# Copies on ScalarE and a scatter moved forward, and products on constant tables that nobody reads added to TensorE

### What does this kernel compute?

```python
def reference(x, ...):
    for layer in range(DEPTH):                      # DEPTH = 2
        if layer % 2 == 0:
            mix = attention_mixer(x, ...)
        else:
            mix = gdn_mixer(x, ...)
        x = layer_norm(DEEPNORM_ALPHA * x + mix, mix_ln_g[layer], mix_ln_b[layer])
        ffn = moe_ffn(x, router_w, router_bias, moe_w1[layer], moe_w3[layer], moe_w2[layer])
        x = layer_norm(DEEPNORM_ALPHA * x + ffn, ffn_ln_g[layer], ffn_ln_b[layer])
    return x

# moe_ffn: sigmoid router, group-limited top 2 of 32 experts, then for the tokens xb of expert e
hb = jax.nn.silu(xb @ w1[e]) * (xb @ w3[e])
y = hb @ w2[e]
```

### Which lines change?

On ScalarE the copies of the first two pieces of the transposed x, made so far after both inverse roots of a mixer's norm, are made between the root of t = 0 and that of t = 1. On TensorE the scatter of the last-but-one expert's result is issued between the last expert's w1 and w3 products. At four places TensorE runs products of the identity with 384 columns of a constant table, written to PSUM bank 7 and read by nobody: three after the logits of t = 0 and two after the first three residuals (in each layer's router), two before the last expert's w3 products (in each layer), and nine at the start of the delta layer. In all these are 3 + 2 + 2 in layer 0 and 3 + 2 + 2 + 9 in layer 1.

```diff
--- before.py
+++ after.py
@@ -690,6 +690,11 @@
         @block.tensor
         def _(pe):
             mm, transpose = nc.tensor.matmul, nc.tensor.transpose
+
+            def unread(n):
+
+                for _ in range(n):
+                    mm(psum[7][:, 0:3 * P], ident, const[:, 0:3 * P], start=True, stop=True)
 
             def att_ready(u):
                 pe.wait_ge(slot_full[slot_att(u)], 16 * ATT_FILL[u])
@@ -862,6 +867,8 @@
                         last = mm(psum[5 + 2 * t][q * NE:(q + 1) * NE, 0:P], rw[:, j], xT[:, j, t * P:(t + 1) * P],
                                   start=(j < TILES), stop=(j >= TILES), tile_position=(0, q * NE))
                     last.then_inc(lgT_ps, 1)
+                    if t == 0:
+                        unread(3)
                 for t in range(NT):
                     pe.wait_ge(lgT_sb, NT * layer + t + 1)
                     last = mm(psum[6][:, t * NE:(t + 1) * NE], lgT[:, t], k("stack"), start=True, stop=True)
@@ -872,6 +879,7 @@
 
                 for h in range(3):
                     residual(h)
+                unread(2)
                 pe.wait_ge(a_sb, layer + 1)
                 r = psum[6]
                 mm(r[:, 0:NE], upper_b[:], both_b[:, 0], start=True, stop=True)
@@ -926,6 +934,10 @@
                         pe.wait_ge(s.gpt, n + (2 + s.g))
 
                         for m in range(2):
+                            if m and ends_here:
+                                scatter(s, (b - 1) % GROUP, n + 1)
+                                if piece:
+                                    unread(2)
                             pe.wait_ge(*filled[m])
                             for j in range(DJ):
                                 for h in range(TILES):
@@ -933,7 +945,8 @@
                                               slot_tile(slots[m])[:, j, h * FH:(h + 1) * FH],
                                               start=(j == 0), stop=(j == DJ - 1), tile_position=(0, h * CAP))
                             last.then_inc((s.w1_used, s.h_ps)[m], 1)
-                        scatter(s, (b - 1) % GROUP, n + 1)
+                        if not ends_here:
+                            scatter(s, (b - 1) % GROUP, n + 1)
                         pe.wait_ge(s.hm, n + (1 + s.e))
                         for g in range(TILES):
                             for h in range(TILES):
@@ -998,6 +1011,7 @@
                 transpose(psum[7][:, 0:P], cw_in, ident).then_inc(cw_ps, 1)
 
             def gdn():
+                unread(9)
                 transpose_x(2, 0)
                 conv_weights()
                 transpose_x(2, 1)
@@ -1296,9 +1310,21 @@
             def copy(o, i, **kw):
                 return do(o, i, ACT.Copy, **kw)
 
+            def evacuate_xT(n, bs=range(3)):
+                for b in bs:
+                    t, q = b // 2, b % 2
+                    act.wait_ge(xT_ps, 4 * n + b + 1)
+                    copy(xT[:, 4 * q:4 * q + 4, t * P:(t + 1) * P],
+                         psum[xT_bank(n, b)][:].rearrange("p (j t) -> p j t", j=4)).then_inc(xT_sb, 1)
+                    if n == 2 and b == 1:
+                        act.wait_ge(cw_ps, 1)
+                        copy(cw, psum[7][:, 0:P]).then_inc(cw_sb, 1)
+
             def inverse_root(n):
 
                 for t in range(NT):
+                    if n % 2 == 0 and t:
+                        evacuate_xT(n + 1, range(2))
                     var, r, w, half = (spread[:, t, i:i + 1] for i in range(4))
                     act.wait_ge(var_sb, 2 * (2 * n + t + 1))
                     act.wait_ge(init, 2)
@@ -1311,16 +1337,6 @@
                         act.wait_ge(rstd_sb, 2 * n + 1)
                         act.wait_ge(y_sb, 2 * n + 1)
                         copy(y[:, 0], y[:, 0], scale=r).then_inc(y_unit, 1)
-
-            def evacuate_xT(n):
-                for b in range(3):
-                    t, q = b // 2, b % 2
-                    act.wait_ge(xT_ps, 4 * n + b + 1)
-                    copy(xT[:, 4 * q:4 * q + 4, t * P:(t + 1) * P],
-                         psum[xT_bank(n, b)][:].rearrange("p (j t) -> p j t", j=4)).then_inc(xT_sb, 1)
-                    if n == 2 and b == 1:
-                        act.wait_ge(cw_ps, 1)
-                        copy(cw, psum[7][:, 0:P]).then_inc(cw_sb, 1)
 
             def attention():
                 evacuate_xT(0)
@@ -1368,7 +1384,7 @@
                         evacuate_qkT(2 + (s - 3) // 4, (s - 3) // 2 % 2)
 
             def moe(layer):
-                evacuate_xT(1 + 2 * layer)
+                evacuate_xT(1 + 2 * layer, (2,))
                 for t in range(NT):
                     act.wait_ge(lgT_ps, NT * layer + t + 1)
                     copy(lgT[:, t], psum[5 + 2 * t][:, 0:P]).then_inc(lgT_sb, 1)
```

### What did one profiled run look like?

The page is one execution under the profiler, slowest core; times in us unless marked ns, Lnnn a source line. Parts: engine busy times, 40 slices in busy tenths (PEclk is TensorE's granted clock), DMA queues, the critical chain, the costliest instruction groups (busy, mean ns, idle before and its releaser), DMA issues.

```text
span 1341.4 us, 38043 instructions
## 1 busy us (share of the span) xinstructions
PE 1121.8 (84%) x16887; PEld 718.7 (54%) x16887; DVE 399.5 (30%) x1109; ACT 235.4 (18%) x618; POOL 17.6 (1%) x30
## 2 busy tenths in 40 slices
PE   8999799867767778859999999978996777787785
PEld 4454456544445445548887558435554544454553
DVE  2254622111111111234469735051221111111113
ACT  1134211101000101124533115011110000010012
POOL 0000000000000000020000000000000000000000
PEclk9999899999999999989999999999999989999998
DMA  9934799999999999993335316779999999999996
GB/s 351 397 127 162 308 416 429 428 429 428 428 428 428 428 428 428 425 396 134 109 118 172 125 65 226 298 303 388 428 429 429 428 427 429 430 428 427 427 426 248
DMA packets 56146, 461.43 MB, mean 344 GB/s; under 512 B 3984, under 2 KB 4416, under 8 KB 31760
## 3 DMA queue, kind: packets, MB, share of 16 engines
q1 hardware_dynamic: 55248, 458.01, 82.8%
q0 software_dynamic: 832, 2.46, 0.5%
HBM read 459.41 MB, written 1.05 MB: 343 GB/s over the span
## 4 chain that ended last, share of the span: by engine, by line
PE 49%; DMA 45%; DVE 2%; ACT 2%; issue 1%; POOLq 0%; POOL 0%; SPq 0%; DVEq 0%; ACTq 0%
DMA ring<-in_moe_w 42%; PE bank L932 8%; PE bank L1044 8%; PE bank L749 6%; PE bank L1120 4%; PE bank L1267 4%; DMA arena<-in_moe_w 3%; PE bank L890 3%; PE bank L955 3%; PE bank L800 2%; PE bank L913 2%; PE bank L941 1%; PE bank L1223 1%; PE bank L714 1%; ACT arena L1297 1%
## 5 line engine op out<-in xcount | busy, mean ns | idle before, releaser
L932 PE MATMUL bank<-ring,arena 128*32 128x128 f32 x4544 | 151.7, 291 | 106.3 <-DMA ring<-in_moe_w 96.0
L932 PEld LDWEIGHTS bank<-ring,arena 128*32 128x32 f32 x4544 | 133.1, 117 | 121.3 <-DMA ring<-in_moe_w 85.9
L932 PE MATMUL bank<-arena 128*32 128x128 f32 x3520 | 112.6, 283 | 64.1 <-DMA arena<-in_moe_w 43.5
L932 PEld LDWEIGHTS bank<-arena 128*32 128x32 f32 x3520 | 98.8, 114 | 76.1 <-DMA arena<-in_moe_w 49.6
L1297 ACT ACTIVATE arena<-bank 128x256 f32<-128x256 f32 (+4 forms) x179 | 75.8, 425 | 340.1 <-PE bank L903 137.1
L890 PE MATMUL bank<-x,pick 128*32 128x256 f32 x1024 | 131.2, 636 | 0.4 <-DVEq L1770 0.4
L1825 DVE SCALAR_TENSOR_TENSOR gated<-gated,bank 128x128 f32<-128x128 f32 x64 | 18.4, 288 | 353.1 <-ACT gated L1385 353.1
L1044 PE MATMUL bank<-xy,ring 128*128 128x256 f32 x512 | 114.1, 380 | 0.0
L1044 PEld LDWEIGHTS bank<-xy,ring 128*128 128x128 f32 x512 | 95.8, 190 | 13.7 <-issue 1.2
L955 PE MATMUL bank<-ring,hT 128*32 128x256 f32 x1632 | 98.8, 382 | 0.4 <-ACT hT L1297 0.4
L1385 ACT ACTIVATE gated<-bank 128x128 f32<-128x128 f32 x64 | 17.8, 278 | 415.4 <-PE bank L932 415.4
(11 more groups left out here) (247 smaller groups left out, 1013.7 us busy)
## 6 DMA issues: line engine op xcount, KB each, us to landing
ring<-in_moe_w SPq DMA_DIRECT2D x121, 2048.0 KB, 40.6
arena<-in_moe_w SPq DMA_DIRECT2D x65, 2048.0 KB, 40.4
ring<-in_gdn_w_in SPq DMA_DIRECT2D x12, 2048.0 KB, 9.7
ring<-in_ab_w_in SPq DMA_DIRECT2D x5, 2048.0 KB, 20.5
ring<-in_gdn_w_out SPq DMA_DIRECT2D x4, 2048.0 KB, 8.7
held<-in_moe_w SPq DMA_DIRECT2D x2, 2048.0 KB, 21.5
ring<-in_ab_w_out SPq DMA_DIRECT2D x2, 2048.0 KB, 25.8
xy<-in_moe_w SPq DMA_DIRECT2D x2, 2048.0 KB, 14.3
```

The lines of the kernel that those rows point to most:

```text
L932: last = mm(psum[5][h * CAP:(h + 1) * CAP, m * FH:(m + 1) * FH], xeT[:, j], slot_tile(slots[m])[:, j, h * FH:(h + 1) * FH], start=(j == 0) ...
```

### What were the times without the change?

| | before |
|---|---|
| median of 3 (lowest to highest) | 1340.95 us (1340.9 to 1342.15) |
| the profiled execution's own time | 1343.32 us |
| its span | 1341.4 us |
| mean granted TensorE clock | 0.968 |
| PE busy | 1121.8 us, 84% |
| DVE busy | 399.5 us, 30% |
| ACT busy | 235.4 us, 18% |
| mean DMA rate | 344 GB/s |

### What happened to the run time?

New time over old: 1.002, so close to no change.

| | before | changed |
|---|---|---|
| median (lowest to highest) | 1342.04 us (1340.72 to 1344.09), 12 runs | 1344.81 us (1341.82 to 1347.33), 12 runs |
| the profiled execution's own time | 1343.32 us | 1342.58 us |
| its span | 1341.4 us | 1340.8 us |

The ratio is 1.002, with a 95% interval of 1.0013 to 1.0027: slower by about 2.8 us. The traces are therefore read for places and for what single stretches took, and the timed runs for the total.

The account below looks back on a forecast made before the run. The weight stream was taken as the bound once the preloaded slots are used up. Routers 3.2, last experts 3.0 and delta layer's start 0.5 made 6.7 us off 1340.95: 1334.2 us, between 1330.5 and 1338.0.

Parts of the forecast that it names:

- the nine products at the start of the delta layer: Start of the delta layer: nine products partly cover the 7.60 us wait, counted as 0.5 of a possible 1.1 us.
- 0.3 us for a product: Start of the delta layer: each of the nine products was taken to last 0.3 us.
- the fallen clock: Start of the delta layer: the clock has probably fallen again despite the products, so 0.5 of 1.1 us was counted.
- The routers: Each layer's router: early copies start transposes 0.8 us earlier, near full speed worth another 0.8; 1.6 us per layer.
- one for one: Expert stage: bringing the first expert forward, up to about 2.3 us per layer, moves the whole weight stream and its end.
- The last experts: Last expert, both layers: scatter and two products fill the wait before w3, saving 1.5 us each, 3.0 in all.
- moving the scatter alone saves nothing: Last expert: the scatter moved by itself gains nothing, since it used to cover the gate's wait.
- the routers' 3.2 us: Routers of both layers: early copies and transposes near full speed, 1.6 us per layer, 3.2 in all.
- My strongest counter-case: Clock stays low, half-speed constant products delay work about 1 us at five places, less early copies' gain: 1344.4 us; slower 0.04.

### Why was the prediction wrong?

I forecast 6.7 us less and the kernel took 2.8 us more (1344.81 us against 1342.04; ratio 1.002, interval 1.0013 to 1.0027).

**Main cause: the nine products at the start of the delta layer.** I had counted them as a small gain (0.5 us), since TensorE waited 7.60 us for x there. The wait was real, but most of it was not open to these products. They stand behind TensorE's branch on the token count: TensorE waits for the count, loads it into a register and jumps over the code for experts with more than 32 tokens. The profile of the changed kernel shows that the first of the nine starts 6.17 us after the last scatter ("issue", a wait for no other engine). By then x is 1.4 us from ready, and the nine take 7.65 us. The transposes start 6.1 us after x is ready, and the projections 4.4 us later than before, counted from the scatter. Without the nine the kernel took 1339.42 us instead of 1344.81; put alone into the kernel before they made it 1346.26 instead of 1342.17. So they cost 4.1 to 5.4 us, more than the whole measured loss of 2.8.

The step that failed is twofold. First, a row that says "7.60 <-POOL x" names what ended the wait last; it doesn't say that TensorE could have run something else during it. Another hold, 6 us long, lay hidden under the longer one and came out only when there was work to run. Second, the size of a product was wrong: I took 0.3 us for a product of 384 float32 columns, which no row shows for a whole product; it is about what half a product takes. A row of the router before had shown the size, three residual products of 512 columns, in six records:

```profile
153.50 2.82 PE L871 MATMUL bank<-x,const 128*128 128x512 f32 x6
```

That is 0.94 us each, or 0.7 for 384 columns. Measured are 0.73 us per product in the router's row of three and 0.67 in a row of nine at full clock (6.07 us, with the nine ahead of the branch). At half clock it is 1.28 us: in the changed kernel the weight loads of the nine, two to a product, start 0.64 us apart until 595.05. With 0.3 us each the nine would have been a harmless 2.7 us; they took 7.65. I had also feared the fallen clock, and it was low here, 0.50 from 590 to 595 us, the 1.2 GHz level. But it isn't what made the loss: it lengthened the nine by 1.6 us over the 6.07, and the full clock behind them gave 1.6 us back. At full clock throughout they would still have ended 4.7 us after x.

**What the 6 us are.** With the loads of the delta layer held back, so that the DMA share was 0.05 instead of 1.06, they shrank to 3.03 us. With four products ahead of the branch and one behind it, that one still started 6.16 us after the scatter, so the wait runs while TensorE works on what is already issued. With all nine ahead of the branch the nine ran at full clock, the transposes followed x with 1.16 us instead of 1.97, and the kernel took 1338.11 us, 0.9971 of before (0.996 to 0.9981). The wait thus belongs to the place behind the branch, and about half of it goes with the full DMA engines. The Trainium skill, page "Runtime: NRT & Kernel Launch", section "Instruction fetch mechanics", says that a taken branch to code outside the engine's current window makes it fetch that code by DMA before it goes on. By that rule the traces agree: the wait depends on the DMA load and overlaps with issued products. The DMA view adds that in the four traces with products behind the branch two packets of the instruction queues, close together, fall into the wait. In the changed kernel they lie at 589.6 and 590.0 us, and with the loads held back they come at once behind the scatter, which ends at 586.18:

```profile
q8 instruction: 1, 0.02, 11.5%
q14 instruction: 1, 0.01, 3.6%
...
q8 instruction: 1, 0.02, 12.2%
q14 instruction: 1, 0.01, 5.5%
```

(The first two lines are the changed kernel from 589.5 to 590.1 us, the others the kernel with the loads held back from 586.5 to 587.0.) From the second packet to the first product behind the branch it is 2.4 us in both, and 2.6 us with the nine alone and with four ahead and one behind. So what the full DMA engines add lies ahead of these packets. That the wait is the fetch itself is still not shown: the view doesn't name the engine a packet is for, no run moved the code, and no run parted the branch from the wait for the count and the register load ahead of it. ScalarE does the same three things and went on after 0.64 us.

**The routers: right at the first expert, not at the stream's end.** I said that the early copies and a kept clock bring the first expert forward by 1.6 us in each layer, and that this moves the weight stream one for one while its gap lasts. From the first transposes to the first expert's w1 it was 20.60 and became 18.80 us; in layer 1 it went from 20.58 to 19.05 us. The DMA gap behind the first expert, 2.3 us before, closed to shares of 0.77 and 0.94. But what counts is when the last expert's w3 products start, as they come last in the stream but for w2. In layer 0, from the first transposes on, it was 435.37 us in the kernel before and 434.52 with the nine alone, which changes nothing here. It was 434.74 in the changed kernel and from 433.84 to 435.78 in the five other kernels with the reorderings, 434.8 in the mean of the six. No gain near 1.8 us can be seen there. In layer 1 it was 434.49 and 434.20 without the reorderings, and 432.68 to 433.91 with them, some 1.2 us less. So the step that failed here is "one for one": not all of what the first expert gained came out at the end of the stream, and in layer 0 none that stands out from the scatter of the traces. Why is open.

**The last experts: right in size, wrong in what earned it.** I priced a clock kept through the wait for w3 at 1.5 us in each layer, to be had by the scatter and two unread products, and said that moving the scatter alone saves nothing. In the changed kernel's trace the w3 products took 1.96 and 2.29 us instead of 3.45. In the kernel before with the nine added, where nothing differed at this place, they took 2.48 and 2.84 us, but there the half clock fell on the scatter behind them instead (2.09 and 1.88 us, not 1.15):

```profile
579.54 2.48 PE L937 MATMUL bank<-arena 128*32 128x128 f32 x64 [2.61 <-DMA arena<-in_moe_w]
581.95 2.09 PE L918 MATMUL bank<-const,arena 32*128 32x256 f32 x16
...
1324.02 2.84 PE L937 MATMUL bank<-ring,arena 128*32 128x128 f32 x64 [2.69 <-DMA ring<-in_moe_w]
1326.80 1.88 PE L918 MATMUL bank<-const,arena 32*128 32x256 f32 x16
```

From the start of w3 to the transposes of the gated activations it was 4.50 and 4.43 us in layer 0 in these two kernels, and 4.50 and 4.58 in layer 1. With the scatter moved it was 3.0 us in layer 0 in every trace, and 2.99 to 3.61 in layer 1. That is 1.5 and 0.9 to 1.5 us saved. The failed step is the other one: with both reorderings and no unread product at all it was 3.00 and 2.99 us, the w3 products took 1.95 us in both layers, and the kernel 1340.06 us. The scatter itself fills the wait enough to hold the clock there, at no cost, as TensorE still waits 1.04 us for VectorE ahead of those transposes. The two unread products added nothing that can be seen.

**The sum.** All but the nine gave 2.75 us (0.9981, interval 0.9972 to 0.9991), not the 6.2 that I had for it. The two reorderings alone gave about 2.1 us of that (0.9985, interval 0.9975 to 0.9994). By the traces the last experts gave about what I had for them, so the routers' 3.2 us is the term that was too big; but neither was timed alone, and how the 2.75 us divide can't be settled from these runs. Single traces differ too much by the clock alone: from the last scatter to the second router's first transposes, with the same order of work, it took 296.92 us in the kernel before, 299.10 without the nine and 299.13 without any unread product. The granted clock was 1.00 from 600 us on in the first and still 0.54 from 603 to 605 us in the second.

My strongest counter-case had the unread products at half speed pushing real work back by 1 us at five places, for 1344.4 us. The time came out near it by luck: one place lost 4 to 5 us, not five small ones, and the routers' and last experts' unread products ran at full clock in the trace.

### What carries over to other kernels?

A wait with a named releaser is not a free slot: check with one small added instruction when the engine can really run something there, above all behind a branch, and put filler (work added only to keep the engine busy) ahead of the branch if at all. Price an added instruction from a row of the same shape and count how many records one call makes. When a block seems to run faster in another trace, read the block behind it too: the low clock may only have moved on. And before filler is added to hold a clock, move real work into the wait: here the moved scatter did the same at the last experts.

### What did the runs show of the hardware?

- Behind a branch TensorE issued nothing for 5.94 to 6.17 us with the DMA engines full, and for 3.03 us with them at a share of 0.05, counted from the end of the last issued product. With 2.85 us of products ahead of the branch the wait visible behind them was 3.38 us; with 6.07 us of them the next work started with its own operand, 1.59 us after they ended.
- In this wait two packets of the instruction queues stand close together, and the first product follows the second packet by 2.4 to 2.6 us in four traces. With the DMA engines full that packet came 3.4 to 3.8 us after the scatter's end, with them empty 0.6 us.
- ScalarE, at its own branch on the same count, went on after 0.64 us (changed kernel, from the last copy to its table load) while the DMA engines were just as full. Why it waits so much less was not tried.
- A float32 product of 384 columns is two MATMUL records and took 0.67 to 0.78 us at full clock and 1.28 us at half clock.
- The clock fell around a wait of 2.6 to 2.9 us ahead of w3 at both ends in both traces with the old order, but it held through waits of 2.76 and 2.62 us ahead of the last expert's w1 in two others (1.95 and 1.96 us), as through those of 1.43 and 1.51 us ahead of w3.
